# Window sums of a pooling mixer on GpSimd instead of VectorE, and whole context rows gathered for an expert layer

### What does this kernel compute?

```python
def _window_mean(u, w, axis):
    # centred mean over offsets [-w//2, w-w//2-1], clipped at the borders
...
def _pool_mixer(u, rows, w_pool, pool_scale):       # POOL_WINDOWS = (2, 4, 8, 16)
    ug = u.reshape(B, L, N_POOL_GROUPS, POOL_GROUP_W)
    for g, w in enumerate(POOL_WINDOWS):
        x_g = ug[:, :, g, :]
        if rows is None: m = _window_mean(x_g, w, 1)
        else: m = window mean along the 64 columns, then along the 16 rows of the grid
        outs.append(m - x_g)
    y = jnp.einsum('blgc,gcd->blgd', d, w_pool)
...
def _ec_moe(h, w_router, w_exp_gate, w_exp_up, w_exp_down):
    aff = jax.nn.softmax(flat @ w_router, axis=-1)
    g, idx = lax.top_k(aff.T, cap)
    xs = flat[idx]
    hid = silu(einsum('ecd,edf->ecf', xs, w_exp_gate)) * einsum('ecd,edf->ecf', xs, w_exp_up)
    out = einsum('ecf,efd->ecd', hid, w_exp_down) * g[..., None]
    y = zeros.at[idx.reshape(-1)].add(out)
```

### What was edited?

The function doubling and its callers move from VectorE's program to GpSimd's, which runs the groups 3, 2, 1, 0 as their inputs arrive, each after VectorE has pooled the group before it (semaphore box_ready one way, pooled the other). VectorE keeps the rest of the pooling, at later places in its order. In the expert layer the context rows are gathered whole, 16 partitions of 1024 elements, turned by eight transposes of 16x128, and scaled by four small operations on ScalarE and four on VectorE in place of two VectorE operations of 128x128. The index of the first gather no longer waits for the spread indices.

```diff
+            for q, g in enumerate(POOL_ORDER):          # on GpSimd, after the loads of small weights
+                if q > 0:
+                    pool.wait_ge(pooled, q)
+                pool.wait_ge(job_read, JOB[("P", g)] + 1)
+                doubling(g, pad_c[:, q % 2, :], box_c, along_line(box_c[g % 2], 0, N_CTX), along_line, N_CTX)
+                doubling(g, pad_l[:, q % 2, :, :], wide, tall[:, PAD:PAD + GRID_H, :], along_row, GRID_W)
+                doubling(g, tall, high, along_column(high[g % 2], 0, GRID_H), along_column, GRID_H)
+                pool.nop().then_inc(box_ready, 1)
...
-                    link(dve.tensor_tensor(dst, take(src, a - left, b - left), take(src, a + right, b + right), ALU.add))
+                    link(pool.tensor_tensor(dst, take(src, a - left, b - left), take(src, a + right, b + right), ALU.add))
...
             scan(0, 0)
-            windows(3)
-            pooling(3)
             scan(0, 1)
             modulate(5)
             scan(1, 0)
-            windows(2)
-            pooling(2)
+            pooling(3)
             conv(2)
             scan(1, 1)
             modulate(7)
             conv(3)
             scan(2, 0)
+            pooling(2)
             scan(2, 1)
-            windows(1)
-            pooling(1)
             modulate(9)
             scan(3, 0)
-            windows(0)
-            pooling(0)
+            pooling(1)
             gated(0)
             scan(3, 1)
+            pooling(0)
...
-                pool.indirect_dma_start(x_part[:, :], None, h_rows.rearrange("t (k n) -> (t k) n", n=P),
-                                        bass.IndirectOffsetOnAxis(ap=gi_part[:, :], axis=0))\
+                pool.indirect_dma_start(x_c[:, :], None, h_rows, bass.IndirectOffsetOnAxis(ap=gi_ctx[:, :], axis=0))\
...
-                ins = pe.transpose(ps[:, 5, 0:P], x_part[:, :], ident[:, :])
+                for k in range(KC):
+                    ins = pe.transpose(ps[:, 5 - k // 4, k * CAP_C:(k + 1) * CAP_C], x_c[:, k * P:(k + 1) * P],
+                                       ident[0:CAP_C, 0:CAP_C])
...
+                for k in range(4):                      # ScalarE, input_front
+                    last_i = act.activation(xt[:, k, CAP_L:CAP], ps[:, 5, k * CAP_C:(k + 1) * CAP_C], ACT.Identity,
+                                            scale=scale_a[:, k, 1:2], bias=mod[:, SHIFT2 + k, 1:2])
...
-                dve.tensor_tensor(c, ps[:, 5, 0:P].rearrange("p (k n) -> p k n", n=CAP_C), ...scale..., ALU.mult)
-                ins = dve.tensor_tensor(c, c, ...shift..., ALU.add)
+                for k in range(4, KC):                  # VectorE, input_back
+                    ins = dve.tensor_scalar(xt[:, k, CAP_L:CAP], ps[:, 4, k * CAP_C:(k + 1) * CAP_C], scale_a[:, k, 1:2],
+                                            mod[:, SHIFT2 + k, 1:2], ALU.mult, ALU.add)
...
+            gather_index(0)                             # waits for routed 5 instead of 7
             dve.wait_ge(parts_spread, 2)
             dve.tensor_copy(g_part[:, :], ps[:, 4, 0:NE]).then_inc(routed, 1)
             dve.tensor_scalar(i_part[:, :], ...).then_inc(routed, 1)
-            gather_index(0)
```

More of the change, by code:

```diff
@@ L142, in hybrid_step_kernel @@
         gi_lat, gi_ctx = sb("gi_lat", [CAP_L, 1], u32), sb("gi_ctx", [CAP_C, 1], u32)
-        gi_part = sb("gi_part", [P, 1], u32)
         si_lat, si_ctx = sb("si_lat", [CAP_L, 1], u32), sb("si_ctx", [P, 1], u32)
@@ L219, in hybrid_step_kernel @@
         x_c = sb("x_c", [CAP_C, D], stack=moe)
-        x_part = sb("x_part", [P, P], stack=moe)
         xt = sb("xt", [P, KC, CAP], stack=moe)
@@ L250, in hybrid_step_kernel @@
         decay_ready, scan_done, gelu_used = sem("decay_ready"), sem("scan_done"), sem("gelu_used")
-        pooled = sem("pooled")
+        box_ready, pooled = sem("box_ready"), sem("pooled")
         lines_ready, lines_turned, lines_kept, lines_stored = (sem("lines_ready"), sem("lines_turned"), sem("lines_kept"),
@@ L271, in hybrid_step_kernel @@
         rows_copied, parts_spread = sem("rows_copied"), sem("parts_spread")
-        ctx_raised = sem("ctx_raised")
         si_ready, ctx_scaled = sem("scatter_index_ready"), sem("ctx_scaled")
@@ L620, in input_front @@
                 for k in range(4):
-                    last_i = act.activation(xt[:, k, 0:CAP_L], ps[:, 6, k * P:(k + 1) * P], ACT.Identity,
+                    act.activation(xt[:, k, 0:CAP_L], ps[:, 6, k * P:(k + 1) * P], ACT.Identity,
                                    scale=scale_a[:, k, 0:1], bias=mod[:, SHIFT2 + k, 0:1])
+                for k in range(4):
+                    last_i = act.activation(xt[:, k, CAP_L:CAP], ps[:, 5, k * CAP_C:(k + 1) * CAP_C], ACT.Identity,
+                                            scale=scale_a[:, k, 1:2], bias=mod[:, SHIFT2 + k, 1:2])
                 last_i.then_inc(xt_front, 1)
@@ L702, in _, with doubling, along_row, along_column @@
             pool.nop().then_inc(pads_ready, 1)
+            def doubling(g, first, middle, final, take, size):
+                spans, a, b = [], 0, size
+                for s in range(g, -1, -1):
+                    spans.insert(0, (a, b))
+                    h = max(1, 2 ** (s - 1))
+                    a, b = a - h, b + h
+                src = first
+                for s, (a, b) in enumerate(spans):
+                    left, right = (1, 0) if s == 0 else (2 ** (s - 1), 2 ** (s - 1))
+                    dst = final if s == g else take(middle[s % 2], a, b)
+                    link(pool.tensor_tensor(dst, take(src, a - left, b - left), take(src, a + right, b + right), ALU.add))
+                    src = middle[s % 2]
+            def along_row(buf, a, b):
+                return buf[:, :, PAD + a:PAD + b]
+            def along_column(buf, a, b):
+                return buf[:, PAD + a:PAD + b, :]
+            def along_line(buf, a, b):
+                return buf[:, PAD + a:PAD + b]
+            wide = [b[:, 0:GRID_H * PW].rearrange("p (r w) -> p r w", w=PW) for b in box]
+            high = [b[:, :].rearrange("p (r w) -> p r w", w=GRID_W) for b in box]
+            for q, g in enumerate(POOL_ORDER):
[6 more added lines that the diff above has]
+                pool.nop().then_inc(box_ready, 1)
             pool.wait_ge(state_kept, 1)
@@ L907, in scan @@
                     dve.nop().then_inc(scan_done, 1)
[L909 to L919, removed]
-                    link(dve.tensor_tensor(dst, take(src, a - left, b - left), take(src, a + right, b + right), ALU.add))
[L921 to L941, removed]
             def pooling(g):
-                dve.wait_ge(pads_ready, 1)
                 q = POOL_ORDER.index(g)
                 dve.wait_ge(small_loaded, SMALL)
+                dve.wait_ge(box_ready, q + 1)
                 d = y_t[:, g, 0:N_LAT].rearrange("p (r w) -> p r w", w=GRID_W)
@@ L1158, in gather_index @@
             def gather_index(e):
-                dve.wait_ge(routed, 7)
+                dve.wait_ge(routed, 5)
                 dve.tensor_copy(gi_lat[:, :], column(i_lat, e))
-                dve.tensor_copy(gi_part[:, :], column(i_part, e))
                 dve.tensor_copy(gi_ctx[:, :], column(i_ctx, e)).then_inc(gi_ready, 1)
@@ L1175, in input_back @@
                 dve.wait_ge(x_turned, e + 1)
[L1176 to L1179, removed]
                 for k in range(4, KC):
@@ L1182, in input_back @@
                                       mod[:, SHIFT2 + k, 0:1], ALU.mult, ALU.add)
-                dve.wait_ge(ctx_raised, e + 1)
-                ins = dve.tensor_tensor(c, c, mod[:, SHIFT2:SHIFT2 + KC, 1].unsqueeze(2).broadcast_to([P, KC, CAP_C]),
-                                        ALU.add)
+                for k in range(4, KC):
+                    ins = dve.tensor_scalar(xt[:, k, CAP_L:CAP], ps[:, 4, k * CAP_C:(k + 1) * CAP_C], scale_a[:, k, 1:2],
+                                            mod[:, SHIFT2 + k, 1:2], ALU.mult, ALU.add)
                 ins.then_inc(xt_back, 1)
```

### What does the profiler show before the change?

One profiled execution on the slowest core, in us unless ns is written; L12 is line 12 of the kernel. 1 busy time (PEld: TensorE's weight loads), 2 busy tenths in 40 slices (PEclk: granted clock), 3 DMA queues, 4 the chain that ended last, 5 costly groups with the idle time before them and its releaser, 6 DMA issues.

```text
span 1315.6 us, 20209 instructions
## 1 busy us (share of the span) xinstructions
PE 1205.0 (92%) x8261; PEld 1068.9 (81%) x8261; DVE 441.4 (34%) x923; ACT 289.8 (22%) x603; POOL 142.7 (11%) x199
## 2 busy tenths in 40 slices
PE   5899899997999707999999999999999999999992
PEld 3555555555888607999999999999999999999992
DVE  5457895865238891010010010110110110110123
ACT  4124464614444301100100100100100100100122
POOL 2400000000111101011011011011011011011022
PEclk9699999998999857999999999999999999999996
DMA  9922321125233574798898898898899899898854
GB/s 323 311 71 90 96 96 43 54 96 192 97 120 121 199 248 148 262 299 254 294 293 255 291 291 263 284 290 272 280 289 276 280 288 278 278 288 276 268 178 165
DMA packets 251716, 289.32 MB, mean 220 GB/s; under 512 B 5952, under 2 KB 239600, under 8 KB 251424
## 3 DMA queue, kind: packets, MB, share of 16 engines
q1 hardware_dynamic: 239560, 253.84, 59.2%
q0 software_dynamic: 10592, 30.19, 9.1%
q10 hardware_dynamic: 1528, 4.81, 0.9%
HBM read 265.20 MB, written 23.61 MB: 220 GB/s over the span
## 4 chain that ended last, share of the span: by engine, by line
PE 60%; DVE 0%; POOL 0%; ACT 0%; DMA 0%; issue 0%; POOLq 0%; ACTq 0%; DVEq 0%
PE ps L1494 57%; PE ps L1456 1%; PE ps L1465 1%; DMA x_part<-h_rows,gi_part 0%; ACT junk L640 0%; POOL rstd L677 0%; POOL out_dram L771 0%; PE ps L1457 0%; PE ps L1471 0%; DVE o_c L1205 0%; DVE o_l L1213 0%; DVE xt L1181 0%; DVE x_l L1254 0%; ACT junk L653 0%; POOL rstd L678 0%
## 5 line engine op out<-in xcount | busy, mean ns | idle before, releaser
L1494 PE MATMUL ps<-xt,raw 128*128 128x144 f32 x3072 | 384.3, 287 | 1.9 <-DVE xt L1184 1.9
L1494 PEld LDWEIGHTS ps<-xt,raw 128*128 128x128 f32 x3072 | 381.0, 191 | 2.3 <-issue 2.3
L1494 PE MATMUL ps<-hid,more 128*128 128x144 f32 x2048 | 253.5, 286 | 0.0
L1494 PEld LDWEIGHTS ps<-hid,more 128*128 128x128 f32 x2048 | 251.8, 190 | 0.0
L1357 PE MATMUL ps<-h_t,raw 128*128 128x384 f32 x576 | 195.3, 501 | 11.1 <-ACT r_a L536 9.4
L1357 PEld LDWEIGHTS ps<-h_t,raw 128*128 128x128 f32 x576 | 111.6, 195 | 93.0 <-ACT r_a L536 14.3
L1169 DVE TENSOR_TENSOR hid<-ps,gate_s 128x288 f32<-128x288 f32 x64 | 29.3, 458 | 399.3 <-PE ps L1494 399.3
L1494 PE MATMUL ps<-xt,more 128*128 128x144 f32 x1024 | 128.1, 286 | 0.0
L1494 PEld LDWEIGHTS ps<-xt,more 128*128 128x128 f32 x1024 | 126.5, 190 | 0.0
L607 ACT ACTIVATE gate_s<-ps 128x288 f32<-128x288 f32 x64 | 26.3, 411 | 428.0 <-PE ps L1494 428.0
L1208 DVE SCALAR_TENSOR_TENSOR o_part<-ps,sg_ctx,g_part 128x128 f32<-128x128 f32 x15 | 5.3, 351 | 277.3 <-PE ps L1471 277.3
(11 more groups left out here) (262 smaller groups left out, 1014.4 us busy)
## 6 DMA issues: line engine op xcount, KB each, us to landing
more<-in_w_exp_down_dram SPq DMA_DIRECT2D x64, 1024.0 KB, 4.9
raw<-in_w_exp_gate_dram SPq DMA_DIRECT2D x48, 1024.0 KB, 7.3
raw<-in_w_exp_up_dram SPq DMA_DIRECT2D x48, 1024.0 KB, 8.2
raw<-in_w_mod_dram SPq DMA_DIRECT2D x24, 1024.0 KB, 11.9
more<-in_w_exp_gate_dram SPq DMA_DIRECT2D x16, 1024.0 KB, 5.3
more<-in_w_exp_up_dram SPq DMA_DIRECT2D x16, 1024.0 KB, 5.0
raw<-in_w_in_dram SPq DMA_DIRECT2D x6, 1024.0 KB, 7.8
y_rows<-x POOLq DMA_DIRECT2D x9, 512.0 KB, 5.0
```

Source lines behind the costliest of these rows:

```text
L1494: ins = pe.matmul(ps[:, j % BANKS, i * CAP:(i + 1) * CAP], e_unit(j)[:, c, i * P:(i + 1) * P], src[:, c, :], start=(c == 0), stop=(c == KC ...
```

### How fast was the old version?

| | before |
|---|---|
| median of 3 runs (lowest to highest) | 1315.75 us (1315.41 to 1317.42) |
| profiled execution, its span | 1317.42 us, 1315.6 us |
| TensorE / VectorE / ScalarE / GpSimd busy | 1205.0 / 441.4 / 289.8 / 142.7 us |
| mixer, 112 to 302 us: TensorE / VectorE / ScalarE / GpSimd busy | 180.07 / 148.38 / 89.16 / 0.00 us |
| routing's end, 460 to 500 us: TensorE busy, granted clock | 1.67 us, 0.50 |
| experts, 500 to 1260 us: TensorE busy, granted clock | 757.54 us, 0.99 |
| window sums (L920) on VectorE, all 27 steps | about 31 us |
| last operation ahead of the routing's small products (L1150) ends; first index copy (L1161) starts | 492.85 us; 494.46 us |

### What was expected?

TensorE bounds: busy 180.07 of 190 us in the mixer, never waiting in the expert loop. 1315.75 + 5.6 - 0.8 + 10 = 1330.5 us, 1318.2 without exclusion; a smaller price being likely, 1327 us, range 1316.5 to 1337.

### Did it help?

The edit cost 1.5% of the run time.

The changed kernel takes 1336.4 us as the median of four executions (1334.31 to 1338.18), against 1315.88 us: a ratio of 1.0153, 95% interval 1.0136 to 1.0171, or 20.5 us more. The profiled execution's span grew from 1315.6 to 1334.3 us.

The account below looks back on a forecast made before the run.

Parts of the forecast that it names:

- likeliest case: Mixer: VectorE and GpSimd exclude each other while both read two tensors; plus 10 us, sum 1330.5 us, chance 65 in 100.
- the collision: Mixer: VectorE's wide operations wait for GpSimd's window sums; plus 10 us.
- a later eviction into r_a: Mixer: the activation of 139.43 slips by about 8 us because the scan ready at 125.15 waits.
- later groups: Mixer: groups after the first slip add 2 us.
- the scan's waits: Mixer: the scan ready at 125.15, five wide operations, waits up to four times some 4 us.
- case without exclusion: Mixer: GpSimd merely slow, VectorE's relief frees the 2.32 us wait; minus 2.3 us, sum 1318.2 us.
- GpSimd's speed: Mixer: an add with two reads takes 2.0 to 2.6 ns per element, group 3 some 30 us.
- the small transposes: Expert loop: eight at 0.05 to 0.06 us for one large at 0.11 add 0.35 us per expert, 5.6 over 16.
- The start of the first expert: Expert layer: first gather's index 1.5 us earlier, 0.7 us taken back by slow first transposes and extra evictions; minus 0.8 us.

### Why was the prediction right in direction and where its sum was off?

The prediction said 1327 us, slower, in a range up to 1337; the kernel took 1336.4, near its upper end.

**The cause.** The 20.5 us are two losses of about the same size. In the mixer, the window additions moved to GpSimd make VectorE's scans and convolutions wait; the mixer's part of the change alone costs 9.7 us. In the expert layer, eight small transposes in place of one large one hold TensorE, which has no idle time there to hide them, for 0.69 us more per expert; the expert layer's part alone costs 11.2 us.

**The mixer's half, foreseen.** The prediction's likeliest case was that the two engines exclude each other while both read two tensors. They do: the window sums on GpSimd and the scans and convolutions left on VectorE stretch one another. The first scan operation, 1.36 us long by itself, started while GpSimd was inside a sum and ended 1.22 us after that sum, so it waited for nearly the whole of it. With the mixer's part of the change alone the kernel took 1325.3 us, 9.7 over the 1315.6 before; with GpSimd's additions replaced by fills, which read nothing, in the same order and over the same scan, it took 1311.3. So whether the engines exclude each other decides between 4.3 us gained and 9.7 us lost. The Trainium skill (SBUF — State Buffer, section "SBUF: two separate sides") says that a VectorE instruction with two SBUF inputs contends with a GpSimd instruction that reads SBUF, and not with one that only writes it. By that rule the additions should stretch VectorE and the fills should not; both traces agree (a scan operation at 3.87 to 5.01 us beside additions, 1.36 us beside fills).

**Its price, right in total and not in its parts.** The prediction gave the collision 10 us: 8 for a later eviction into r_a, the tile that TensorE's next jobs wait for, and 2 for later groups. From the first pooled group to the output projection the full change took 10.5 us more. That the totals agree is partly luck. The eviction was 5.6 us later and not 8: the scan lost 11.2 us to the turns, but no longer stood 5.7 us behind VectorE's own window sums (before, its inputs were complete at 125.15 and it began at 130.83). The prediction put the scan's waits at up to 16 us and the slip at 8, and doesn't say how the one follows from the other. A second eviction cost 2.4 us, where 2 were set for later groups. The remaining 2.5 us were in no term: behind waits of 3.3, 3.4 and 8.9 us TensorE's next 48 matmuls took 17.4, 17.4 and 18.3 us and not the 15.75 that they take behind one of 1.0, and the granted clock of the stretch up to 150 us was 0.87 where it had been 0.96. So the step from a wait to the stage's time lacked the matmuls behind the wait. It lacked them on the other side too: with fills the wait of 3.3 us shrank to 1.0 and the stage gained 4.0 us, where the prediction's case without exclusion counted 2.3.

**GpSimd's speed, right.** An addition over 1920 elements took 4.26 us, 2.2 ns per element, within the prediction's estimate of 2.0 to 2.6, and all sums of group 3 took from 109.99 to 138.55, 28.6 us, for an estimate of 30, their waits for VectorE included. VectorE's additions of that sort took 1.1 to 1.2 ns per element (2.16 us for 1920, 1.22 for 1024).

**The term that was mis-sized: the small transposes.** The prediction took 0.05 to 0.06 us for each of the eight, less 0.11 for the large one they replace, 0.35 us per expert and 5.6 us in all. Measured, an expert takes 49.70 us for 49.01, 0.69 more, which is 10.4 us over fifteen, and the expert layer's part alone costs 11.2 us, with an interval of 8.2 to 12.6. The single price was nearly right: 0.063 us. What was missing is a price per group. With only one small transpose per expert the loop is already 0.25 us longer (49.26 us), though a transpose of 0.063 in place of one of 0.11 should have made it shorter. That leaves 0.30 us for each time that TensorE goes here from 128-row to 16-row weights and back: 0.10 at the transpose and 0.20 in the 160 matmuls behind (19.80 us for 19.60). So 8 x 0.063 + 0.30 - 0.11 = 0.69. These are the pieces of two measured cases, one and eight transposes, and no third count tests them; nor does a run tell the 16 rows of the weights from the 16 moving columns. The Trainium skill (TensorEngine Tiling (Array Packing), section "Key Properties") says that a change of tiling mode drains TensorE; if the 16-row weights run in another mode, a group should by that rule cost something at its edges whatever its length, and the 0.30 us agree with that. Whether the mode changes here, and whether a drain fills the 0.30 us, no run shows.

**The start of the first expert.** The prediction had 1.5 us from an earlier index of the first gather and 0.7 us given back, 0.8 gained. The earlier index brought 1.8 us (from the routing's first copy out of PSUM to GpSimd's start on the gather 2.11 us for 3.87), but the first transposes and evictions, with four small evictions behind four large ones on ScalarE, took 5.58 us for 4.11, and the gathers 0.1 us more. Together 0.2 us gained up to the first expert's first weight matmul.

**The pull to the middle.** The likeliest case by the prediction's own terms was 1330.5 us, and it named 1327 to leave room for a smaller collision. The collision was not smaller, and the small transposes cost about twice their term: the mis-sized transposes are most of the 5.9 us between 1330.5 and 1336.4. Alone the two halves cost 9.7 and 11.2 us, together 20.5: neither hid behind the other.

### What carries over to other kernels?

Before moving work from VectorE to an idle GpSimd, list what VectorE does in the same microseconds: where both sides read two tensors they took turns here, and at 2.2 ns per element against 1.2 GpSimd's turns were the longer ones. A test is cheap: put fills in place of GpSimd's operations, and see whether VectorE's lengths return. In a loop bound by TensorE, count not only the matmuls added but also each switch to small ones and back (0.30 us here), and for each new wait the slower matmuls behind it (1.7 us behind one of 3.3 us here).

### What did the runs show of the hardware that was not expected?

A group of 16x128 transposes between 128x128 matmuls cost 0.30 us beyond the transposes themselves, two thirds of it behind the group. And GpSimd's fills, harmless to operations with two inputs, did hold up a VectorE operation with one: the pair of L975, two scalings of 256 elements, took 1.39 us beside a fill, where it took 0.62 us with GpSimd idle (139.43 us in the kernel before). So two inputs are not the only case in which the two engines meet. In the kernel with the mixer's part alone GpSimd's first sum of group 2, over 134 elements, took 0.91 us beside a VectorE scaling of one tensor that had begun before it (164.21 and 164.05 us), and 0.41 in the full change, where GpSimd began first.
